# Product-key expert rows on one core: head 1 of tile 0 chosen with head 0, picks from then on, other queries behind groups of picks, smaller groups at both ends

### Which function is being tuned?

```python
def peer_ffn(h, wq, subkeys, u, v):          # 8 heads, 128 x 128 experts, top 16
    q = (hf @ wq).reshape(T, PEER_HEADS, 2, PEER_QDIM // 2)
    s = jnp.einsum('thpd,hpnd->thpn', q, subkeys)
    s1, i1 = lax.top_k(s[:, :, 0], PEER_TOPK)
    s2, i2 = lax.top_k(s[:, :, 1], PEER_TOPK)
    cand = s1[..., :, None] + s2[..., None, :]          # 16 x 16 sums, flattened
    cand_idx = i1[..., :, None] * N_KEYS + i2[..., None, :]
    top_s, pos = lax.top_k(cand, PEER_TOPK)
    idx = jnp.take_along_axis(cand_idx, pos, axis=-1)
    w = jax.nn.softmax(top_s, axis=-1)
    act = jax.nn.gelu(jnp.einsum('cd,chkd->chk', x, u[idx]), approximate=False)
    return jnp.einsum('chk,chkd->cd', w * act, v[idx])
```

### What was edited?

Head 1 of tile 0 is computed from plain float32 beside head 0, so units 0 and 1 are both chosen before tile 1 is normed; heads 0 and 1 of tile 1 follow later, behind groups of picks. Picks are handled in groups that lie in `QUADS` of four: the first twelve quads in pairs, the last quad singly, the others whole. The queries and scores of the other heads go behind picks. A second block of the arena holds the weights of head 1, so the first 36 picks use 9 slots, the next 60 use 12, and then there are 16; before, the first 84 used 12, and then there were 16.

```diff
+    QUADS = PICKS // G
+    HALVED = 12
+    groups = []
+    for j in range(QUADS):
+        size = 2 if j < HALVED else 1 if j == QUADS - 1 else G
+        groups += [(j, G * j + i, size) for i in range(0, G, size)]
...
-    first_wq = block16(13).rearrange("p (u k c) -> p u k c", u=2, k=KB)
+    first_wq = [block16(i).rearrange("p (u k c) -> p u k c", u=2, k=KB) for i in (13, 11)]
...
-    slot_of = [block16(i) for i in range(6, 12)] + [spare[:, :]]
+    slot_of = [block16(i) for i in range(6, 11)] + [spare[:, :]]
     AT_ONCE = len(slot_of)
     slot_of += [block16(12), block16(14), block16(15)]
     AFTER_OUT = len(slot_of)
-    slot_of += [block16(13), hT[:, :, :].rearrange("p k s -> p (k s)")]
+    slot_of += [block16(13), block16(11), hT[:, :, :].rearrange("p k s -> p (k s)")]
...
-    GROWN = 7 * EARLY
+    phases = [(0, AFTER_OUT), (4 * AFTER_OUT, EARLY), (4 * AFTER_OUT + 5 * EARLY, len(slot_of))]
...
# TensorE
             project(0)
             transposes(0)
-            pe.wait_ge(wq_loaded, 32)
+            pe.wait_ge(wq_loaded, 64)
             first_queries(0)
             pe.wait_ge(subk_loaded, 32)
             first_scores(0)
-            project(1)
-            transposes(1)
             first_queries(1)
             first_scores(1)
-            pe.wait_ge(h_low, 2)
-            queries(2)
-            queries(3)
-            queries(4)
-            scores(1)
-            queries(5)
-            scores(2)
-            for j in range(GROUPS):
+            project(1)
+            pe.wait_ge(sc_sb, 2)
+            for j in range(QUADS):
                 picks(j)
+                if j == 0:
+                    transposes(1)
+                if j == 1:
+                    pe.wait_ge(h_low, 2)
+                    queries(4)
+                    queries(5)
+                if j == 2:
+                    scores(2)
+                    queries(6)
+                if j == 3:
+                    second_queries(0)
+                if j == 4:
+                    queries(7)
...
# ScalarE
             first_keep_queries(0)
             first_keep_scores(0)
+            first_keep_queries(1)
+            first_keep_scores(1)
             parts_high(0)
+            weights(0)
             squares(1, 0)
-            split_high(2)
+            coefficients(0)
             squares(1, 1)
+            split_high(4)
+            coefficients(1)
             root(1)
-            split_high(3)
+            split_high(5)
             evacuate(1)
             parts_high(1)
-            first_keep_queries(1)
-            weights(0)
-            first_keep_scores(1)
-            split_high(4)
-            keep_queries(1)
-            split_high(5)
-            keep_scores(1)
-            split_high(6)
-            keep_queries(2)
-            keep_scores(2)
...
# VectorE
             for part in stage:
                 part(0)
+            first_level(1)
             residual(1, 0)
+            pairs(1)
+            dots(0)
+            places(1)
+            weigh(0)
             residual(1, 1)
+            experts_of(1)
+            dots(1)
             mean(1)
-            split_low(2)
+            weigh(1)
             scale(1)
-            evacuate(1)
-            split_low(3)
-            parts_low(0)
-            parts_low(1)
-            dots(0)
             split_low(4)
             split_low(5)
-            weigh(0)
-            first_level(1)
-            dots(1)
-            split_low(6)
-            pairs(1)
-            places(1)
-            experts_of(1)
-            split_low(7)
-            first_level(2)
-            weigh(1)
-            for j in range(2, GROUPS):
-                dots(j)
+            parts_low(0)
...
+            for j in range(1, QUADS):
+                for n, i in enumerate(of_quad(j)):
+                    dots(i)
+                    if (j, n) == (1, 0):
+                        evacuate(1)
+                    if (j, n) == (1, 1):
+                        parts_low(1)
...
+                    for part, u in choose_at.get((j, n), []):
+                        stage[part](u)
...
+                    weigh(i)
```

More of the change, by code:

```diff
@@ L846, in merge_and_peer @@
     G = 4
-    GROUPS = PICKS // G
+    QUADS = PICKS // G
[4 more added lines that the diff above has]
+        groups += [(j, G * j + i, size) for i in range(0, G, size)]
+    of_quad = lambda j: [i for i, group in enumerate(groups) if group[0] == j]
     DIAGS, WQ = 8, 2 * HEADS
@@ L881, in merge_and_peer, with place_of @@
     slot_of += [T.ring1_tile[:, 2 * i:2 * i + 2, :].rearrange("p a c -> p (a c)") for i in range(2)]
-    GROWN = 7 * EARLY
-    place_of = lambda n: n % EARLY if n < GROWN else (n - GROWN) % len(slot_of)
+    phases = [(0, AFTER_OUT), (4 * AFTER_OUT, EARLY), (4 * AFTER_OUT + 5 * EARLY, len(slot_of))]
+    def place_of(n):
+        start, count = [x for x in phases if x[0] <= n][-1]
+        return (n - start) % count
     slot = lambda n: slot_of[place_of(n)]
@@ L890, in merge_and_peer @@
         turn.append(len(past))
-    raw = lambda u: late_ring.piece(u - 2).rearrange("p (k c) -> p k c", k=KB)
+    raw = lambda u: late_ring.piece(u - 4).rearrange("p (k c) -> p k c", k=KB)
     parts_of = lambda u: [T.w_parts[:, u % 2, a, :].rearrange("p (k c) -> p k c", k=KB) for a in range(2)]
@@ L906, in merge_and_peer @@
     tok = lambda t: slice(t * P, (t + 1) * P)
-    SPREAD = range(HEADS - 3)
+    ALL_KEPT = HEADS + 2
+    kept = lambda u: (1, 2, 3, 4, 7, 8, 9, 10)[u] if u < HEADS else ALL_KEPT
     with nc.Block() as block:
@@ L918, in _ @@
             sync.wait_ge(merge_ready, 4)
-            for u in range(2):
-                sync.dma_start(first_wq[:, u, :, :].rearrange("p k c -> p (k c)"), T.stream1(G_WQ + u)).then_inc(wq_loaded, 16)
+            for u in range(4):
+                sync.dma_start(first_wq[u // 2][:, u % 2, :, :].rearrange("p k c -> p (k c)"), T.stream1(G_WQ + u)).then_inc(wq_loaded, 16)
             sync.wait_ge(ring.used, G_OUT + 4)
-            for u in range(2, WQ):
-                late_ring.issue(sync, u - 2, T.stream1(G_WQ + u))
+            for u in range(4, WQ):
+                late_ring.issue(sync, u - 4, T.stream1(G_WQ + u))
         @block.gpsimd
@@ L933, in _ @@
                     elif place_of(n) >= EARLY:
-                        pool.wait_ge(sc_sb, HEADS + 1)
-                    elif place_of(n) >= AFTER_OUT:
-                        pool.wait_ge(q0_ps, 2)
+                        pool.wait_ge(sc_sb, ALL_KEPT)
+                    elif place_of(n) > AFTER_OUT:
+                        pool.wait_ge(q0_ps, 4)
                         pool.wait_ge(h_low, 2)
+                    elif place_of(n) == AFTER_OUT:
+                        pool.wait_ge(q0_ps, 3)
                     elif place_of(n) >= AT_ONCE:
@@ L961, in project @@
                 for c in range(8):
-                    if t == NT - 1 and c == 4:
-                        pe.wait_ge(sc_sb, 1)
                     ring.arrived(pe, G_OUT + c)
@@ L980, in transposes, with first_queries, first_scores, second_queries @@
                     last.then_inc(bank_ready, 1)
-            def first_queries(t):
+            def first_queries(hd):
                 for b in range(2):
-                    pe.wait_ge((h_act, h_dve)[b], 4 * (t + 1))
+                    pe.wait_ge((h_act, h_dve)[b], 4)
                     for c in range(2):
-                        dst = ps[:, 2 + 4 * t + c, 0:P]
                         for k in range(4 * b, 4 * b + 4):
-                            last = nc.tensor.matmul(dst, first_wq[:, c, k, :], hT[:, k, tok(t)], start=(k == 0), stop=(k == KB - 1))
+                            last = nc.tensor.matmul(ps[:, 2 + 4 * hd + c, 0:P], first_wq[hd][:, c, k, :], hT[:, k, tok(0)],
+                                                    start=(k == 0), stop=(k == KB - 1))
                 last.then_inc(q0_ps, 1)
-            def first_scores(t):
-                pe.wait_ge(q_sb, t + 1)
+            def first_scores(hd):
+                pe.wait_ge(q_sb, hd + 1)
                 for c in range(2):
-                    last = nc.tensor.matmul(ps[:, (7, 2)[t], c * NKEYS:(c + 1) * NKEYS], qT[:, 0, c, tok(t)], subk[:, c, :],
+                    last = nc.tensor.matmul(ps[:, 4 + hd, c * NKEYS:(c + 1) * NKEYS], qT[:, hd, c, tok(0)], subk[:, 2 * hd + c, :],
+                                            start=True, stop=True)
+                last.then_inc(sc_ps, 1)
+            def second_queries(hd):
+                for c in range(2):
+                    for k in range(KB):
+                        last = nc.tensor.matmul(ps[:, 6 + hd, c * P:(c + 1) * P], first_wq[hd][:, c, k, :], hT[:, k, tok(1)],
+                                                start=(k == 0), stop=(k == KB - 1))
+                last.then_inc(q0_ps, 1)
+            def second_scores(hd):
+                pe.wait_ge(q_sb, (4, 6)[hd])
+                pe.wait_ge(sc_sb, 3 + hd)
+                for c in range(2):
```

(161 more changed lines are left out.)

### Where does the old version spend its time?

The page is one execution under the profiler, slowest core; times in us unless marked ns, Lnnn a source line. Parts: engine busy times, 40 slices in busy tenths (PEclk is TensorE's granted clock), DMA queues, the critical chain, the costliest instruction groups (busy, mean ns, idle before and its releaser), DMA issues. The chain is left out here.

```text
span 2225.8 us, 23770 instructions
## 1 busy us (share of the span) xinstructions
PE 1679.1 (75%) x9174; PEld 812.9 (37%) x9174; DVE 728.4 (33%) x1627; ACT 437.9 (20%) x944; POOL 322.7 (14%) x315
## 2 busy tenths in 40 slices
PE   6998888888778788759787676676666666666765
PEld 6987874444333333329575521111110111111100
DVE  3255258777676766543462200000000000000000
ACT  4255132222122222133520110000000000000001
POOL 0041023344333333300050000000000000000000
PEclk9998999999988988979896787777778777787677
DMA  7451378999999999954000789999999999999997
GB/s 242 133 171 49 123 321 352 420 419 420 419 420 420 420 420 420 420 243 161 1 3 20 287 342 419 420 420 421 420 421 420 421 420 421 420 421 420 420 419 321
DMA packets 111667, 738.58 MB, mean 332 GB/s; under 512 B 14048, under 2 KB 15712, under 8 KB 27616
## 3 DMA queue, kind: packets, MB, share of 16 engines
q1 hardware_dynamic: 74432, 468.91, 52.2%
q0 software_dynamic: 36864, 268.45, 29.2%
q10 hardware_dynamic: 288, 0.08, 0.0%
HBM read 736.35 MB, written 1.05 MB: 331 GB/s over the span
## 5 line engine op out<-in xcount | busy, mean ns | idle before, releaser
L2162 PE MATMUL ps<-arena,xe 128*32 128x512 f32 x2048 | 381.3, 836 | 197.9 <-DMA arena<-in_experts_in 196.3
L1029 PE MATMUL ps<-arena 128*128 128x512 f32 x800 | 407.1, 661 | 120.7 <-ACT arena L1153 120.4
L2233 DVE TENSOR_TENSOR low<-low,ps 128x512 f32<-128x512 f32 x16 | 11.0, 687 | 889.1 <-PE ps L2162 889.1
L1029 PEld LDWEIGHTS ps<-arena 128*128 128x128 f32 x800 | 163.8, 211 | 349.7 <-issue 189.6
L1272 DVE CUSTOM_DVE_ANT_0 arena<-arena,ps 128x1024 f32<-128x1024 f32 x200 | 241.5, 1218 | 116.0 <-DMA arena<-in_peer,arena 113.8
L940 POOL DMA_INDIRECT arena<-in_peer,arena x200 | 190.5, 952 | 448.5 <-PE ps L1029 343.9
L2162 PEld LDWEIGHTS ps<-arena,xe 128*32 128x32 f32 x2048 | 48.9, 124 | 520.4 <-DMA arena<-in_experts_in 498.2
L2186 PE MATMUL ps<-arena,hT 128*32 128x512 f32 x1024 | 166.6, 752 | 78.3 <-DMA arena<-in_experts_down 66.7
L2262 POOL TENSOR_TENSOR low<-h,hT 128x512 f32<-128x512 f32 x2 | 2.5, 1268 | 945.8 <-DVE h L2246 945.8
L1153 ACT ACTIVATE arena<-ident,arena 128x128 f32<-128x128 f32 x256 | 81.8, 390 | 140.9 <-DVE arena L1282 139.0
L2186 PEld LDWEIGHTS ps<-arena,hT 128*32 128x32 f32 x1024 | 25.8, 123 | 200.9 <-DMA arena<-in_experts_down 163.4
(11 more groups left out here) (390 smaller groups left out, 1963.2 us busy)
## 6 DMA issues: line engine op xcount, KB each, us to landing
arena<-in_experts_in SPq DMA_DIRECT2D x256, 1024.0 KB, 26.9
arena<-in_experts_down SPq DMA_DIRECT2D x128, 1024.0 KB, 26.9
ring<-in_stream SPq DMA_DIRECT2D x46, 512.0 KB, 3.9
arena<-in_stream SPq DMA_DIRECT2D x34, 512.0 KB, 3.7
arena<-in_stream SPq DMA_DIRECT2D x14, 1024.0 KB, 7.8
arena<-in_peer,arena POOLq DMA_INDIRECT x200, 25.9
h<-in_x SPq DMA_DIRECT2D x1, 1024.0 KB, 5.2
arena<-in_sel SPq DMA_DIRECT2D x1, 1024.0 KB, 5.8
```

The source lines that it names most:

```text
L1029: last = nc.tensor.matmul(ps[:, 4 + 2 * t + half, :], diag[:, n % DIAGS, :], slot(n)[:, D + half * BANK:D + (half + 1) * BANK], start=firs ...
L2162: last = nc.tensor.matmul(ps[32 * j:32 * (j + 1), 4 + r // KB, :], xe[:, k, :], w[:, j * BANK:(j + 1) * BANK], start=(k == 0), stop=(k == ...
L2233: nc.vector.tensor_tensor(hh, sg, ps[:, 5, :], ALU.mult).then_inc(hh_ready, 1)
```

### How long did it take before?

| what | before |
|---|---|
| median of three runs | 2227.75 us |
| the profiled execution's own time | 2227.61 us |
| its span in the profile | 2225.8 us |
| PE / DVE / ACT / POOL busy | 75% / 33% / 20% / 14% |
| DMA moved | 738.58 MB, mean 332 GB/s |
| pick transfers (queue q0) | 268.45 MB |

### Faster or slower?

The kernel needs nearly the same time, 0.28% less.

| what | before | after |
|---|---|---|
| median of 20 runs each | 2227.76 us | 2221.61 us |
| ratio, 95% interval | | 0.9972 (0.9961 to 0.9983) |
| the profiled execution's own time | 2227.61 us | 2217.62 us |
| its span in the profile | 2225.8 us | 2215.8 us |

The account below looks back on a forecast made before the run. The stage of the picks was taken as bound by DMA. Closing the hole (9 to 10 us) and single picks at the end (about 4.0) gave 13 to 14 us, less about one: 12.7 us, so 2215 us, range 2208 to 2225.

Parts of the forecast that it names:

- the worth of the hole: DMA stream of the picks, 330 to 360 us: 9 to 10 us won of the 10.4 us lacking against 420 GB/s.
- The stage is bound by DMA: Stage of the picks: 256 transfers move 268.45 MB at a steady 420 GB/s; only holes and work behind the last landing count.
- The hole from 330 to 360 us comes from a GELU that stands behind query work: ScalarE's queue: GELU behind queries of heads 1 and 2 waits 7.84 us, so slots come late; 10.4 us lacking.
- The transfers start when they did: Start of the pick stream: transfers should start at the same time as before, since head 0 is still chosen first.
- Single picks leave a quarter of 5.34 us at the end: Stage's end on TensorE: four picks take 5.34 us after the last coefficients; single picks leave one quarter, about 4.0 us go.
- The second block moves forward by the whole sum: Second block, following the stage in sequence: should move forward by the whole 13 to 14 us.
- About one us less for table switches and a first stretch with little slack: Deduction from the 13 to 14 us: about one us for table switches and a first stretch with little slack.
- Nine slots might be too few: Rival, first 36 picks: nine slots cover only 22.3 us; 24 us lost against 14 won, near 2238 us; no own chance given.

### Why the gain was half of the forecast

The main cause of the measured gain: the stream of picks (from the first pick's issue to the last dot product) became 4.8 us shorter, because the first groups no longer wait behind the queries of heads 1 and 2. The work behind the last landing became 3.1 us shorter. Together 7.9 us, where the timing says 6.2 (3.8 to 8.7), and 7.0 between the medians of a second chip. The forecast was 12.7 us, and 2215 us with a range of 2208 to 2225; 2221.6 us lies inside the range, but the gain is half of what was said. The step that failed is the worth of the hole, 9 to 10 us, which came out as 4.8: the old hole was counted as won almost whole, and against the two that the new order opens, 3.0 us at the start of the stream and 4.1 us at the third quad (group of four picks), only about one was set.

- *The stage is bound by DMA, so only holes in the stream and the work behind the last landing count.* This held. The page's slices between hole and end move 419 to 421 GB/s before and after.
- *The hole from 330 to 360 us comes from a GELU that stands behind query work.* The mechanism held, the size failed: "I count 9 to 10 us won here" came out as 4.8. Against 420 GB/s these 30 us lacked 10.4 us. For the stream the old order took 674.3, 674.5 and 674.8 us in three traces, the new one 669.5 to 669.9 in four. The forecast took the hole to be gone; the new order has the same fault at the third quad. ScalarE waits 8.13 us for queries to split the next weights with the third quad's GELU behind it, and 4.1 us of full rate stay lost. With that split put behind the third quad's coefficients, and one set of queries behind its picks, this hole went, a smaller one of 2.5 us came behind it, and the stream took 667.2 us. So the change closed 6.3 us of the hole. Against that stand 3.0 us at the start of the stream: in its first 10 us 3.0 to 3.3 us of full rate are lost in all five traces with the new start, and 0.0 to 0.3 us in the three with the old one, where transfers of query weights already ran when the first pick was issued. And the new stream carries some 0.7 MB less beside the picks, as the weights of head 1 are loaded ahead of it, an estimate of 1.7 us at 420 GB/s. These come to 5.0 us, where 4.8 were measured. That the later weights cause the loss at the start is read from the rows; no run moved them.
- *The transfers start when they did.* Held, as far as the clock allows: from the issue of the stage's first query weights to the first pick the shortest trace of either order shows 35.5 us. In the first pair of traces the first pick came 3.5 us earlier: 2.2 us ahead of the stage, where both kernels are the same code, and 1.3 us in that way (its first 32 matmuls of queries took 5.20 us before and 3.81 after, a matter of the clock), which took 35.5 us in one trace of the old order too. But the engines moved less behind that issue, as said above.
- *Single picks leave a quarter of 5.34 us at the end, 4.0 us won.* The sum came near, 3.1 us, but by luck, with two errors that nearly cancel. The 5.34 us were two picks, not four: the view ended inside the group, whose four picks took 8.8 us (966.84 to 975.6), in part at half clock. And more than one pick stays behind: TensorE was still at the quad before, so it ran without a pause into the single picks, and the end from the last dot product took 6.3 us. With the last quad in two pairs it took the same 6.3 us. At full clock the whole quad took 9.4 us; in part at half clock it was 11.0 against 8.0 with single picks. The difference is 3.1 and 3.0 us.
- *The second block moves forward by the whole sum.* Not in the first pair of traces, where it took 2.5 us longer, and on average in part: the end and the second block together took 324.0 to 324.9 us in three traces with a whole last group and 320.9 to 323.0 us in five with a smaller one, so some 2.4 us of the 3.1 reach the experts. The block's output projection ran either 27.86 or 29.9 us, and the unchanged kernel shows both in two traces: when the granted clock was still 0.5 of full speed at its first matmuls (1.2 in place of 2.4 GHz), it took 2 us more.
- *About one us less for table switches and a first stretch with little slack.* No row gave this size, and the two holes of the new order are far larger. ScalarE loads a table six times from 250 to 345 us where it did so three times, 1.28 us each, and two of the loads stand in front of the third quad's GELU; what they cost by themselves no run separates.
- *Nine slots might be too few* (2238 us). The loss of 24 us did not come. GpSimd has two long waits in the first 36 picks. Through the one of 11.11 us, up to 324.48 us, the engines still moved 417 and 419 GB/s; the one of 10.00 us has the GELU at its root, and with that moved the stream was at 420 and 418 GB/s through that stretch. No run gave the first picks more slots, so what nine cost in the holes that are left stays open.

Each part was also run by itself. With the new start and the whole last quad the kernel took 2220.11 us against 2226.22 us; with the old start and single picks at the end 2223.24 us; with both 2219.20 us on that chip. Each of these differences, 6.1, 3.0 and 7.0 us, is known to about 3 us either way, so they bear out the gain at the start, but not the size of the two parts; that comes from the traces.

### What carries over to other kernels?

When a hole in a DMA-bound stream is filled by reordering, walk the new order too: price the hole that the next wait in the same queue will open, before counting the whole of the old one as won, and look at what else the queues carried when the first transfer of the stream went out, if the new order moves that. When the last group is cut up, ask when the engine behind it will be done with the group before; below that the cut gains nothing. And a row of a view that ends inside a group is not the group: count the instructions (x8 against x16) before using its length.

### What did the runs show of the hardware?

The picks do not end with the DMA stream. Windows of before near the last landings:

```profile
954.00:956.00 2.00, 2.00 (x6) 0.90 (x5) 1.23 (x2) 0.06 (x1) 0.00 (x0) 1.00 0.98 406
956.00:958.00 2.00, 2.00 (x6) 0.83 (x5) 1.06 (x2) 1.42 (x5) 0.00 (x0) 1.00 0.68 283
958.00:960.00 2.00, 2.00 (x7) 0.80 (x6) 0.75 (x3) 0.00 (x0) 0.00 (x0) 1.00 0.14 57
960.00:962.00 2.00, 2.00 (x6) 0.94 (x5) 0.88 (x2) 0.00 (x0) 0.00 (x0) 1.00 0.07 29
962.00:964.00 2.00, 2.00 (x5) 0.57 (x3) 1.23 (x2) 0.00 (x0) 0.00 (x0) 1.00 0.06 25
```

From 960 us the DMA share is 0.07 and 0.06, the work of one engine in 16, while VectorE still gets a landing every 2.48 us up to 964.6 us. So, as far as these rows show, a pick has landed when the slowest engine has done its rows, some 6 us behind most of the others at the end; after shows the same (0.07 and 0.05 from 952 to 956 us, last dot product at 956.3). The Trainium skill (DMA: Bandwidth & Descriptors, Latency and other measured facts) says that two of the 16 engines usually are slower than the rest in traces; the trace agrees that one or two lag, and does not name which.

The same 128 matmuls of an unchanged kernel, the second block's output projection, took 27.86 and 29.94 us. They began at 1219.91 us in one trace and at 1216.03 us in the other; the windows there:

```profile
1216.00:1220.00 4.00, 2.95 (x5) 0.79 (x4) 1.38 (x2) 0.00 (x0) 0.00 (x0) 0.58 0.00 0
1220.00:1224.00 4.00, 4.00 (x19) 3.54 (x20) 0.00 (x0) 0.00 (x0) 0.00 (x0) 1.00 0.81 254
```

```profile
1216.00:1220.00 4.00, 3.97 (x9) 3.20 (x10) 0.00 (x0) 0.00 (x0) 0.00 (x0) 0.50 0.72 260
1220.00:1224.00 4.00, 4.00 (x19) 3.54 (x18) 0.00 (x0) 0.00 (x0) 0.00 (x0) 0.97 1.01 426
```

In the first the granted clock is 1.00 (2.4 GHz) from the first matmul on, in the second it is 0.50 (1.2 GHz) for the first 4 us. The Trainium skill (TensorE: Matmul & The Clock Gate, What's actually happening) says that the place where the clock rises varies from run to run of one kernel; the two traces agree. A single pair of traces can thus be off by some 2.5 us in a stretch that no change touches (the unchanged kernel's second block took 313.0 and 315.5 us), over a third of what this change is worth.
